# Attention heads taken in pairs with early up-projections, and a state space scan whose sums are formed by TensorE

**Trace summary.** How to read it: one execution, slowest core, us unless ns; L and a number is a source line. 1 busy time by engine, 2 the same in 40 slices (tenths; PEclk the granted TensorE clock), 3 DMA queues, 4 the chain that set the end, 5 groups by cost and what they waited for, 6 DMA issues and landing times.

```text
span 2443.3 us, 28860 instructions
## 1 busy us (share of the span) xinstructions
PE 1999.7 (82%) x12526; PEld 1046.5 (43%) x12526; DVE 800.5 (33%) x1592; ACT 263.0 (11%) x447; POOL 0.2 (0%) x4
## 2 busy tenths in 40 slices
PE   8769675767666759589999944599999999999988
PEld 4658663222222226446767631343433433333322
DVE  1665742333333343632043377310111211121112
ACT  1221110111111110530100000000000000000000
POOL 0000000000000000000000000000000000000000
PEclk9879787887887769689999965799999999999999
DMA  6210005899999982004343200199999999999996
GB/s 241 78 65 4 2 2 210 377 430 431 431 430 432 429 357 103 0 1 190 138 172 138 104 0 0 73 429 430 404 408 405 379 430 430 431 429 429 430 431 258
DMA packets 50981, 645.06 MB, mean 264 GB/s; under 512 B 8192, under 2 KB 10496, under 8 KB 12064
## 3 DMA queue, kind: packets, MB, share of 16 engines
q1 hardware_dynamic: 50848, 643.11, 62.9%
HBM read 642.04 MB, written 1.05 MB: 263 GB/s over the span
## 4 chain that ended last, share of the span: by engine, by line
PE 69%; DVE 13%; DMA 12%; issue 4%; ACT 2%; DVEq 0%; SPq 0%; ACTq 0%
PE ps L765 67%; DMA slot<-in_moe_w_up 12%; DVE xn L1931 2%; DVE hT L1931 1%; PE ps L1308 1%; DVE hT L1935 1%; DVE xn L1972 1%; DVE xn L2929 1%; DVE sca L1931 1%; ACT L1690 1%; PE ps L774 0%; DVE x_sb L1938 0%; DVE xn L1935 0%; DVE BK L1931 0%; PE ps L914 0%
## 5 line engine op out<-in xcount | busy, mean ns | idle before, releaser
L765 PE MATMUL ps<-slot,xgT 128*32 128x512 f32 (+2 forms) x2368 | 408.3, 672 | 75.6 <-issue 41.0
L765 PE MATMUL ps<-hT,slot 128*128 128x256 f32 (+2 forms) x1536 | 316.0, 368 | 3.2 <-DVE hT L1935 3.2
L765 PEld LDWEIGHTS ps<-hT,slot 128*128 128x128 f32 (+2 forms) x1536 | 274.6, 185 | 45.9 <-DVE hT L1935 4.3
L765 PEld LDWEIGHTS ps<-slot,xgT 128*32 128x32 f32 (+2 forms) x2368 | 130.9, 133 | 345.3 <-issue 319.5
L765 PE MATMUL ps<-slot,xgh 128*64 128x512 f32 x1120 | 256.1, 600 | 4.3 <-DVE x_sb L1938 2.2
L765 PE MATMUL ps<-slot,hTs 128*64 128x512 f32 (+2 forms) x1232 | 253.5, 596 | 0.9 <-DVE hTs L2467 0.9
L765 PEld LDWEIGHTS ps<-slot,hTs 128*64 128x64 f32 (+2 forms) x1232 | 80.4, 132 | 166.6 <-issue 166.6
L765 PE MATMUL ps<-slot,hT 128*128 128x512 f32 (+1 forms) x320 | 142.3, 605 | 4.1 <-ACT hT L1690 2.3
L765 PEld LDWEIGHTS ps<-slot,xgh 128*64 128x64 f32 x1120 | 76.6, 137 | 145.9 <-issue 136.0
L765 PE MATMUL ps<-slot,hTq 128*32 128x512 f32 x512 | 93.9, 868 | 25.9 <-issue 25.4
L1931 DVE TENSOR_TENSOR hsb<-ps,sgx 64x512 f32<-64x512 f32 (+2 forms) x56 | 38.8, 693 | 232.0 <-ACT sgx L1690 141.1
(11 more groups left out here) (364 smaller groups left out, 1734.6 us busy)
## 6 DMA issues: line engine op xcount, KB each, us to landing
slot<-in_moe_w_gate SPq DMA_DIRECT2D x88, 2048.0 KB, 15.4
slot<-in_moe_w_up SPq DMA_DIRECT2D x88, 2048.0 KB, 16.7
slot<-in_moe_w_down SPq DMA_DIRECT2D x88, 2048.0 KB, 18.6
slot<-in_dffn_w_gate SPq DMA_DIRECT2D x7, 2048.0 KB, 7.7
slot<-in_dffn_w_up SPq DMA_DIRECT2D x7, 2048.0 KB, 12.5
slot<-in_dffn_w_down SPq DMA_DIRECT2D x7, 2048.0 KB, 7.7
slot<-in_w_in_tiles SPq DMA_DIRECT2D x6, 2048.0 KB, 8.5
slot<-in_att_w_in SPq DMA_DIRECT2D x3, 2048.0 KB, 12.1
```

Source lines behind the costliest of these rows:

```text
L765: return nc.tensor.matmul(o, l, r, start=start, stop=stop)
```

**Starting point.**

| what | value |
|---|---|
| median of three runs | 2449.45 us |
| the profiled execution: its own time, its span | 2445.27 us, 2443.3 us |
| TensorE busy, granted clock over the span | 1999.7 us (82%), 0.882 |
| VectorE, ScalarE busy | 800.5 us, 263.0 us |
| DMA | 645 MB, 264 GB/s over the span |

**Task.**

```python
# attention, per query block; 8 "stick" heads of 64 and 8 "latent" heads of 96 (keys and queries) / 64 (values)
z = einsum('bhqd,bhkd->bhqk', q_blk, k) * 64 ** -0.5                  # stick breaking
log_fail = where(earlier, log_sigmoid(-z), 0.0)
log_stick = cumsum(log_fail, axis=3, reverse=True) - log_fail
w = where(earlier, exp(log_sigmoid(z) + log_stick), 0.0);  o = w @ v
c_q = rms_norm(h[..., OFF_CQ:OFF_CKV]); c_kv = rms_norm(h[..., OFF_CKV:OFF_KR])
q = (c_q @ w_q_up);  kv = (c_kv @ w_kv_up)                            # the up-projections of the latent heads
# ... per-head rms norms of q and k, rotary tail, causal softmax, p @ v
x = x + concat(o_sb, o_mla) @ w_out

# S5: 32 groups of 16 channels, 64 complex states each; lam and bb from the parameters
bu = einsum('bsgc,gnc->bsgn', ug, bb)                                 # complex
h[t] = lam * h[t - 1] + bu[t]                                         # over the 256 tokens
y = einsum('bsgn,gcn->bsgc', h_re, c_re) - einsum('bsgn,gcn->bsgc', h_im, c_im)
y = gelu(y + d_skip * u);  z = y @ w_glu;  x = x + z[..., :1024] * sigmoid(z[..., 1024:])
```

**Patch.** In the attention the latents' up-projections stand behind the first of the four stick projections; the other three follow them. The eight heads become four pairs: activations, VectorE operations and the failures' sums work on both heads of a pair at once (768 columns where there were 384), scores are read from PSUM in place of a copy in SBUF, and two rings of two banks each (`sticks`, `latents`) hold a pair's scores. `values(1)` stands in front of the first sums on TensorE. One constant is wider (con 128x2688 becomes 128x2816).

In S5, two kinds of sums leave VectorE. The rotated input is summed by matmuls with the identity and with its negative (`minus`) into PSUM, from which the scan reads; the two products of the back rotation go to C as four terms (`cN` is the negative of the real part of C). VectorE's order is products of step i, back rotation of step i-1, output of step i-2, scan of step i.

```diff
             stick_project(0)
             pe.wait_ge(lat_ready, 1)
...
+            for n in (1, 2, 3):
+                stick_project(n)
...
+            S_.landed(pe, S_.at["sqk"] + 3)
+            V.landed(pe, V.at["kv_up"] + 3)
+            stick_scores(0)
+            values(0)
             pe.wait_ge(heads_ready, 1)
...
             S_.landed(pe, S_.at["headsT"] + 7)
+            latent_scores(0)
+            values(1)
+            S_.landed(pe, S_.at["sv1"])
+            for hp in range(HP):
+
+                pe.wait_ge(fails, hp + 1)
+                b = sticks.claim(pe, sticks.at[f"sums{hp}"])
+                mm(b[:, :].rearrange("p (h e c) -> p h e c", h=2, e=2), cst("after"),
+                   blocks(lf)[:, :, 0::2, :]).then_inc(sticks.filled, 1)
+                b = sticks.claim(pe, sticks.at[f"sums{hp}"] + 1)
+                middle = b[:, 0:T].rearrange("p (h c) -> p h c", h=2)
+                mm(middle, cst("after"), blocks(lf)[:, :, 1, :], True, False)
+                mm(middle, cst("ones"), blocks(lf)[:, :, 2, :], False, True).then_inc(sticks.filled, 1)
+                if hp + 1 < HP:
+                    stick_scores(hp + 1)
+                    latent_scores(hp + 1)
+                pe.wait_ge(p_ready, hp + 1)
...
+            def soft(hp):
+
+                for k in range(2):
+                    b = sticks.take(act, sticks.at[f"z{hp}"] + k)
+                    own(f(sp_[:, k, :], b[:, 0:3 * P], ACT.Abs))
+                own.settle()
+                own(f(sp_, sp_, ACT.Exp, scale=-1.0))
+                own.settle()
+                f(sp_, sp_, ACT.Ln, bias=1.0).then_inc(z_soft, 1)
...
+            def failing(hp):
+
+                dve.wait_ge(z_soft, hp + 1)
+                two = [sticks.take(dve, sticks.at[f"z{hp}"] + k) for k in range(2)]
+                for k in range(2):
+                    own(stt_(lf[:, k, :], two[k][:, 0:3 * P], 0.0, sp_[:, k, :], ALU.max, ALU.add))
+                own.settle()
+                tt(edge(lf), edge(lf), strictly, ALU.mult).then_inc(fails, 1)
+                for k in range(2):
+                    stt_(la[:, k, :], two[k][:, 0:3 * P], 0.0, sp_[:, k, :], ALU.min,
+                         ALU.subtract).then_inc(sticks.emptied, 1)
...
+            for hp in range(HP):
+                if hp:
+                    failing(hp)
+                attempts(hp)
+                normalised(hp)
+                if hp + 1 < HP:
+                    latent_max(hp + 1)
+                dve.wait_ge(w_exp, hp + 1)
+                signal(tt(edge(wT), edge(wT), strictly, ALU.mult), w_ready, hp + 1)
...
+            def s5_turned(i):
+
                 for m in range(2):
+                    bu.landed(pe, bu.at[i] + m)
+                    b = rotated.claim(pe, rotated.at[i] + m)
+                    mm(b[:, 0:T], ident, vst[:, 0, m, 0, :], True, False)
+                    mm(b[:, 0:T], ident, vst[:, 1, m, 1, :], False, True)
+                    mm(b[:, T:2 * T], ident, vst[:, 0, m, 1, :], True, False)
+                    mm(b[:, T:2 * T], minus[:, :], vst[:, 1, m, 0, :], False, True).then_inc(rotated.filled, 1)
...
+                for n in range(4):
+                    for m in range(2):
+                        j = 2 * i + m
+                        o = 32 * (j % 4)
+                        left = (cT[:, j, 0, :], cT[:, j, 1, :], cN[:, j, :], cT[:, j, 1, :])[n]
+                        right = (hcos[:, m, 0, :], hcos[:, m, 1, :], hsin[:, m, 1, :], hsin[:, m, 0, :])[n]
+                        last = mm(b[o:o + 32, 0:T], left, right, n == 0, n == 3)
...
+            for i in range(9):
+                if i < 8:
+                    s5_turned(i)
+                if i:
+                    s5_out(i - 1)
                 if i < 6:
                     s5_in(i + 2)
...
+            for i in range(10):
                 if i < 8:
+                    s5_products(i)
+                if 0 < i < 9:
+                    s5_states(i - 1)
+                if i > 1:
+                    s5_outputs(i - 2)
+                if i < 8:
+                    s5_scan(i)
```

More of the change, by code:

```diff
@@ new lines, in _, with latent_max @@
+            blocks = lambda x: x.rearrange("p h (b c) -> p h b c", b=3)
+            edge = lambda x: blocks(x)[:, :, 0::2, :]
+            strictly = cst("before").unsqueeze(1).unsqueeze(1).to_broadcast([P, 2, 2, P])
+            def latent_max(hp):
+                for k in range(2):
+                    b = latents.take(dve, latents.at[f"s{hp}"] + k)
+                    own(tt(mz[:, k, 0:P], b[:, 0:P], cst("causal")[:, P:2 * P], ALU.add))
+                    tt(mz[:, k, P:3 * P], b[:, P:3 * P], cst("causal"), ALU.add).then_inc(latents.emptied, 1)
+                own.settle()
+                latents.landed(dve, latents.at[f"s{hp}"] + 1)
+                own(vec.tensor_reduce(st[:, 32:34], mz[:, :, 0:P], AXX, ALU.max))
+                own(vec.tensor_reduce(st[:, 34:36], mz[:, :, P:3 * P], AXX, ALU.max))
+                own.settle()
+                signal(ts(st[:, 36:40], st[:, 32:36], -(MQK ** -0.5), ALU.mult), maxed, hp + 1)
@@ L2946, in _, with s5_products @@
-            V.landed(dve, s5_item("out", 7))
+            C_, S2 = vst[:, 0], vst[:, 1]
+            def s5_products(i):
+                for m in range(2):
+                    b = bu.take(dve, bu.at[i] + m)[:, :].rearrange("p (c t) -> p c t", c=2)
+                    if i:
+                        rotated.take(dve, rotated.at[i - 1] + m)
+                    tt(C_[:, m], b, tiled(rot[:, 0, 2 * i + m, :], 2), ALU.mult)
+                    tt(S2[:, m], b, tiled(rot[:, 1, 2 * i + m, :], 2), ALU.mult).then_inc(bu.emptied, 1)
@@ new lines, in s5_scan @@
+            def s5_scan(i):
+                if i:
+                    dve.wait_ge(s5_h, 2 * i)
+                for m in range(2):
+                    b = rotated.take(dve, rotated.at[i] + m)
+                    dec = q(3)[:, 2 * i + m:2 * i + m + 1].to_broadcast([P, T])
+                    for k in range(2):
+                        ins = vec.tensor_tensor_scan(scanned[:, m, k, :], dec, b[:, k * T:k * T + T], 0.0,
+                                                     ALU.mult, ALU.add)
+                    ins.then_inc(rotated.emptied, 1)
@@ new lines, in s5_states, with s5_outputs @@
+            def s5_states(i):
+                rotated.landed(dve, rotated.at[i] + 1)
+                if i:
+                    dve.wait_ge(s5y.filled, i)
+                for m in range(2):
+                    tt(hcos[:, m], scanned[:, m], tiled(rot[:, 0, 2 * i + m, :], 2), ALU.mult)
+                    tt(hsin[:, m], scanned[:, m], tiled(rot[:, 1, 2 * i + m, :], 2), ALU.mult).then_inc(s5_h, 1)
+            def s5_outputs(i):
+                o, j = 64 * (i % 2), i // 2
+                b = s5y.take(dve, s5y.at[i])
+                stt_(yT[o:o + 64, j, :], uT[o:o + 64, j, :], pcol("sd", j)[o:o + 64, :], b[o:o + 64, 0:T],
+                     ALU.mult, ALU.add).then_inc(s5y.emptied, 1)
```

319 lines of the change are left out of this document (132 added, 187 removed).

**Effect.** Faster: a run takes 2.9% less time than it did.

The changed kernel takes 2378.86 us (median of four runs, 2375.49 to 2380.9) against 2450.97 of the kernel before, run beside it: a ratio of 0.9707, 95% interval 0.969 to 0.9724, or 72.1 us less. The forecast was 2394, the range 2375 to 2417; in total, what came is the case called rival A (2376 to 2379), to which the prediction gave one chance in five. The profiled execution took 2378.69.

The account below looks back on a forecast made before the run. TensorE held 69% of the chain of waits; the attention loop was a chain through three engines, S5 bound by VectorE. 2449.45 less 41.8 (attention) and 14.0 (S5) gave 2393.7, so 2394, range 2375 to 2417.

Parts of the forecast that it names:

- rival A: Full clock in both attention loop and S5: 48.1 and 22.4 saved, up to 2.7 in the gate, 2376 to 2379; chance 0.20.
- The hole and what follows it: Attention before the first sums: TensorE's 15.66 us wait for VectorE's norms goes, TensorE is late next, first sums at 982.2.
- The loop at the full clock: Attention loop over heads: 10.4 us a pair at full clock, with 8 table loads fewer, 10.3 us, the largest part.
- The loop's clock: Attention loop: mixed clock, so the middle of 10.4 and 14.2, 12.3 us a pair; 41.8 us saved in attention.
- The loop's start and end: Attention loop: starts effectively at 985.5 after ScalarE's table load and probabilities, ends at 1028.3 against 1070.1 before.
- The tail: End of the attention loop, after three periods of pairs: 5.9 us, with 5.3 and 6.4 as the other values.
- S5's instructions: S5, per step: VectorE 7.95 us; TensorE 6.2 to 6.8 at the full clock, 12.9 at the low one.
- S5's clock: S5: mixed clock as in the loop before, 9.0 us a step, 74.6 in all, 14.0 us saved.
- The extra mode of tiling: S5: three tiling modes a step instead of two; eight more changes in series near 3 us, making the sum 2397.
- the two ends: S5 outside its eight steps: 2.6 us, for first filling, added to the steps.
- A's last 2.7 in the gate: Gate's projection behind S5: up to 2.7 us saved, since TensorE would enter it at the full clock.
- C: S5 does not overlap: at the low clock a step is one chain of 18.5 us, total 2474; chance 0.03.
- D: Attention loop: pairing does not halve ScalarE's table loads, 9 of the 41.8 lost, total 2403; chance 0.07.

Follow-up runs that it names:

- The undoing: Changed kernel with all four stick projections, and ScalarE's copies of them, again ahead of the up-projections, pairs kept: 2396.85 us, 18.0 over the changed kernel.
- the filled loop: Changed kernel plus four unread matmuls per pair of heads on TensorE, ahead of its wait for the masked weights: 2380.37 us, ratio 0.971.
- the series order: Changed kernel with S5's steps not interleaved: products, scan and back rotation of the same step one after the other, TensorE's order matched: 2404.61 us, ratio 0.9823.

**Why the prediction was right or wrong.**

- *The hole and what follows it*: right. First sums 72.2 us behind the latents, worked out as 982.2 - 910.0 = 72.2. TensorE itself was late next, as said; VectorE's norms ended 5 us ahead of need. The undoing shows 16.9 us for it.
- *The loop at the full clock*: right, 10.4 worked out, 10.1 measured with the clock held at 1.00. Of its gain of 27.7 the eight loads that went make 10.3, if a load cost the kernel before what an added one costs the changed kernel (1.28, on the path); it is the largest part for which a run gives a price. The rest is the shorter list of ScalarE, the overlap and the clock, which no run took apart.
- *The loop's clock*: the step that failed. "The clock was mixed here before (0.68) and TensorE keeps its work while the stage shrinks, so I take the middle, 12.3." Measured 10.8 at 0.91. A share of busy time was taken for a clock: TensorE was busy 74% of the loop before, and 69% after (27.14 of 39.18) at a higher clock. Nor is it the length of a gap: the waits for VectorE were up to 2.0 us a head before and are 2.0 to 2.3 a pair now. Before, the clock fell behind all four of the waits of 1.9 to 2.0 us that came at 2.4 GHz; now it fell behind two of the four (2.29 and 2.20, and not 2.19 and 2.04). What differs more is how long it stayed low. Two windows of the kernel before:

```profile
1029.00:1038.00 9.00, 7.42 (x29) 5.49 (x28) 5.50 (x16) 6.54 (x14) 0.00 (x0) 0.50 0.00 1
1046.00:1055.00 9.00, 7.42 (x29) 5.56 (x28) 5.50 (x16) 6.47 (x14) 0.00 (x0) 0.50 0.00 1
```

  a gap inside the first of them, from the timeline:

```profile
1035.69 0.69 PE L765 MATMUL ps<-wkv_up,sV 128*64 128x256 f32 x1 [1.58 <-DVE wkv_up L1931]
```

  and a window of the kernel after, from a fall of the clock on:

```profile
1004.20:1007.00 2.80, 2.80 (x17) 2.07 (x14) 2.13 (x5) 2.79 (x8) 0.00 (x0) 0.50 0.00 0
```

  Before, the next gap (1.58, at 1034.1) lay inside the stretch at the low clock, and it lasted over 9 us; after, TensorE worked without a gap from the fall on (2.80 of 2.80), and it lasted some 3. The kernel before also came into its loop at 1.2 GHz, behind a wait of 5.37 us ahead of its first sums:

```profile
1003.26 2.07 PE L765 MATMUL ps<-wkv_up,con 128*128 128x128 f32 x8 [5.37 <-DVE wkv_up L1931]
```

  In the changed kernel the second values block stands there, the wait is 0.69, and the same place is passed at 1.00. Which gap lets the clock fall and which not, no run settles; that with the gaps filled it does not fall, the filled loop shows.
- *The loop's start and end*: a second term that failed. The sum put the first sums at 982.2 but let the loop start at 985.5, for a table load and the probabilities of ScalarE; a period of 10.4 holds these already, and the first period measured is 10.22 from the first sums on. The tail, taken as 5.9, was 6.9. So of the 7.0 us by which attention saved more than was forecast (48.8 for 41.8) the clock of the loop makes 4.6, the start 3.3, and the tail takes 1.0 back.
- *S5's instructions*: right within 5%. VectorE 7.95 worked out, 7.54 measured, since instructions that do not wait for each other follow at 0.60 and take 0.68; TensorE 6.2 to 6.8 worked out, 6.63 to 6.68 measured per step. Scans from PSUM cost nothing, as taken.
- *S5's clock*: the same step failed. 9.0 a step was taken from the loop's mixture; the clock was 1.00 until the last step. With TensorE waiting about 1 us a step it did not fall; where the series order gave it 2.8 us and more the mixture came, at 11.5 a step.
- *The extra mode of tiling*, which would have added 3 us in series: not on the path. From start to start, four C instructions take 0.43 us when more of their form follow (1409.84 to 1410.27) and 0.56 when the input does (to 1410.83), so a change of form is there, 0.13 and below the 0.17 to 0.32 that was worked out, but VectorE bounds the step.
- *The rivals*: in total A was the case (48.8 and 22.3 for 48.1 and 22.4), but that its terms meet the stages so closely is luck. The loop was at 0.91 and not at the full clock: its three periods were 1.1 longer than A's and its tail 1.6, and the start that was 3.3 too late hid both. In S5 eight steps were 3.3 shorter than worked out, and the two ends 3.5 longer (6.1 for 2.6), part of it by the clock that fell in the tail. A's last 2.7 in the gate did not come, because of that fall; filled, they came as 2.0. The argument held against A ("at 74% busy the loop had 0.68") was the one that misled. C and D did not come: S5's steps overlapped, and a pair has two loads.

**What to carry to other kernels.**

Forecast TensorE's clock from the gaps of the new order and from the unbroken work behind each, not from the busy share or from the clock of the old order: in S5, waits of 6 to 7 us a step went with 0.51, of 2.8 and more with 0.82, of 1 with 1.00. Price a stage at both clocks, see which engine is the bound at each, and let the gaps pick the case instead of taking the middle; where they are 2 to 3 us, as in the loop and in S5's tail, the same gap went either way here, and both cases stay open. Work that is moved to an idle engine needs an order in which that engine does not wait for each result in turn: the moved sums cost S5 4.5 us in series and won it 22 interleaved. Judge an experiment by the stage that it touches: the total can hide 7 us of another stage's clock.

**What the runs showed of the hardware.**

- Work that nobody reads pays where it fills a gap on TensorE's path (12.1 us for 75 matmuls), and costs where it stands in front of real work (1.7 us in the last pair).
- The same instructions behind the same kind of gap took 19.4 or 21.7 us in S5's projections, and 33.9 to 36.8 in the gate with its norm, by where in them the clock came back. A change can win or lose 2 us in each later stage that it does not touch; the changed kernel lost 2.3 in S5's projections.
- Loads of ScalarE's tables cost 1.28 each on the path and nothing more: two added ones with a logarithm of 0.20 made a pair 2.81 us longer.
- A scan that reads PSUM costs what it costs from SBUF (2.42 and 2.44 us for four of 256 columns).
